# Dense expert tiles over 384 tokens in place of 416, 32 more tokens by indexed reads with four slots side by side on the partitions, and the residual reloaded in two halves

### What is the reference?

```python
def peer_block(xb, w_q, sub_keys, u_tab, v_tab):
    n = xb.shape[0]
    q = (xb @ w_q).reshape(n, PEER_HEADS, 2, PEER_HALF)
    s = jnp.einsum('nhpc,hpkc->nhpk', q, sub_keys.astype(q.dtype)).astype(jnp.float32)
    v1, i1 = lax.top_k(s[:, :, 0], PEER_TOPK)
    v2, i2 = lax.top_k(s[:, :, 1], PEER_TOPK)
    cand = (v1[..., :, None] + v2[..., None, :]).reshape(n, PEER_HEADS, PEER_TOPK * PEER_TOPK)
    cidx = (i1[..., :, None] * PEER_N_KEYS + i2[..., None, :]).reshape(n, PEER_HEADS, PEER_TOPK * PEER_TOPK)
    best, sel = lax.top_k(cand, PEER_TOPK)
    eidx = jnp.take_along_axis(cidx, sel, axis=-1)
    gate = jax.nn.softmax(best, axis=-1)
    u = jnp.take(u_tab, eidx, axis=0)
    hid = jax.nn.gelu(jnp.einsum('nd,nhkd->nhk', xb, u.astype(xb.dtype)).astype(jnp.float32))
    coef = (gate * hid).astype(xb.dtype)
    return jnp.einsum('nhk,nhkd->nd', coef, jnp.take(v_tab, eidx, axis=0).astype(xb.dtype))
```

### Which lines change?

- ND = 384. Rows, v tiles, coefficients, sums and `hid` all have 384 columns. NGT = 12 gate groups, so the gate rows are rows 24 to 71 (48).
- The tokens 384 to 415 (EXTRA = 32) get their picks by indexed reads too. Four slots of the 32 tokens lie side by side on the 128 partitions, so 128 slots take 32 reads. PICKS = 160 reads in each of `u` and `v`.
- For that, DVE makes a copy of the 32 tokens four times over (`hx`), PE turns it with 16 full float32 matmuls (`hTp` 5), and ACT copies it out into the tail columns of H (`htok_x`). Eight small DMAs on POOL bring the indices and gates of the 32 tokens to the partitions, ahead of the first `take_u`.
- `picked_by` is the new schedule: 2 dots in each of rows 21 to 23, 1.5 a row in the gate rows, and 82 dots over the 50 rows 72 to 121 (1.64 a row).
- In `one_hots` the four single comparisons (L2187) become one of 128x512.
- Ahead of the v tiles `x_mid` is reloaded by two DMAs. DVE waits for the first at tile 3 and for the second at tile 11.
- At the v tiles the extra slots come first, into a sum of their own, `ytok_x`; the 160 reads are spread over the 127 tiles. At the end PE folds the four slots together (16 matmuls of 32 columns), ahead of the transposes of the tail, and DVE and ACT handle one more block.

```diff
+TAIL, EXTRA = 128, 32
+T_AT = NT - TAIL
+ND = T_AT - EXTRA
+PICKS = TAIL + EXTRA
...
+        def picked_by(r):
+
+            if r < ROW_P:
+                return 0
+            if r < ROW_C:
+                return 2 * (r - ROW_P + 1)
+            at_c = 2 * (ROW_C - ROW_P)
+            if r < ROW_D:
+                return at_c + (r - ROW_C + 1) * 3 // 2
+            at_d = at_c + (ROW_D - ROW_C) * 3 // 2
+            rows_left = NKEY - 6 - ROW_D
+            return min(PICKS, at_d + -(-(r - ROW_D + 1) * (PICKS - at_d) // rows_left))
+
         def tail_slots(r):
-
-            if r < ROW_C:
-                return range(0)
-            if r < ROW_D:
-                return range((r - ROW_C) * 3 // 2, (r - ROW_C + 1) * 3 // 2)
-            done = 6 * NGT
-            return range(min(TAIL, done + (r - ROW_D) * 6 // 5), min(TAIL, done + (r - ROW_D + 1) * 6 // 5))
+            return range(picked_by(r - 1), picked_by(r))
...
             pool.wait_ge(pk["idx"], 1)
+            for n in range(4):
+                rows_n, cols_n = slice(EXTRA * n, EXTRA * (n + 1)), slice(EXTRA * n, EXTRA * (n + 1))
+                pool.dma_start(eidx_x[rows_n, :], x_idx[:, cols_n]).then_inc(pk["x_in"], 16)
+                pool.dma_start(gate_t[rows_n, TAIL:PICKS], slots[0:NS, 2, Q_EXTRA, cols_n]).then_inc(pk["x_in"], 16)
...
-            for r in range(ROW_C, NKEY):
-                for k in tail_slots(r + 1) if r > ROW_C else tail_two(r):
+            for r in range(ROW_P - 1, NKEY):
+                for k in tail_slots(r + 1):
                     take_u(k)
                 save_hid(r)
...
             pool.wait_ge(e_end, E_V)
-            pool.dma_start(Y, t["x_mid"]).then_inc(x_moved, 16)
+            pool.wait_ge(dotted, PICKS)
+            for half in range(2):
+                pool.dma_start(Y[:, 8 * half:8 * half + 8, :], t["x_mid"][:, 8 * half:8 * half + 8, :])\
+                    .then_inc((x_moved, x_late)[half], 16)
...
+                if r == ROW_C - 2:
+                    pe.wait_ge(pk["slTe"], 1)
+                    pe.wait_ge(h_made, 5)
+                    for k in range(KD):
+                        mm = nc.tensor.matmul(psum[:, 4 + k // 4, (k % 4) * P:(k % 4 + 1) * P],
+                                              hx[:, k, :], ident, start=True, stop=True)
+                    mm.then_inc(pk["hTp"], 1)
...
-            pe.wait_ge(tail_sum, TAIL)
-            pe.wait_ge(y_free, 8 * N_BLOCKS + 12)
+            pe.wait_ge(y_free, 8 * N_BLOCKS + 13)
+            pe.wait_ge(tail_sum, EXTRA)
+            for k in range(KD):
+                mm = nc.tensor.matmul(psum[:, 4, k * EXTRA:(k + 1) * EXTRA], ytok_x[:, k * P:(k + 1) * P], cst("fold"),
+                                      start=True, stop=True)
+            mm.then_inc(tail_T, 1)
+            pe.wait_ge(tail_sum, PICKS)
...
+                four = [P, 4, P]
+                nc.vector.tensor_tensor(oh[:, 1], iota.unsqueeze(1).to_broadcast(four),
+                                        slotT[:, 1, 4 * step:4 * step + 4].unsqueeze(2).to_broadcast(four),
+                                        ALU.is_equal)
                 for n in range(4):
                     tok = 4 * step + n
                     nc.vector.tensor_scalar(oh[:, 0, n], iota, slotT[:, 0, tok:tok + 1], slotT[:, 2, tok:tok + 1],
                                             ALU.is_equal, ALU.mult)
-                    nc.vector.tensor_scalar(oh[:, 1, n], iota, slotT[:, 1, tok:tok + 1], None, ALU.is_equal)
...
-                return range(m - 2 + min(m - 2, 2), m - 1 + min(m - 1, 2))
+                tiles_left, most = 8 * N_BLOCKS - 3, PICKS - 1
+                return range((m - 2) * most // tiles_left, (m - 1) * most // tiles_left)
...
                         if m == 3:
                             dve.wait_ge(x_moved, 48)
+                        if m == 11:
+                            dve.wait_ge(x_late, 16)
```

More of the change, by code:

```diff
@@ L89 @@
 ROW_B, ROW_C = 16, 24
+ROW_P = ROW_C - 3
 ROW_D = ROW_C + 4 * NGT
@@ L497, in program @@
         pk = {n: sem("peer_" + n) for n in
-              "keys_in qs s sev top gexp sl slT slTe eq g gev gfree hTp hTe idx".split()}
+              "keys_in qs s sev top gexp sl slT slTe eq g gev gfree hTp hTe idx x_in".split()}
+        x_idx = selu[0:NS].rearrange("p a q n -> p (a q n)")[:, 0:P]
+        eidx_x = tiu[:, 0, 0:EXTRA]
         hid, e = view(tmp, 0, 2, ND)
-        slotT, e = view(tmp, e, 3, 4 * P)
+        slotT, e = view(tmp, e, 3, ND)
         OH = []
@@ L519, in program @@
         Y = H[:, :, :]
-        dense_rows = [view(arena, 3 * D + b * ND, 1, ND)[0][:, 0, :] for b in range(3)]
-        dense_sq = view(arena, 3 * D + 3 * ND, 1, ND)[0][:, 0, :]
-        tail_sq, e = view(arena, BIG + 4 * CQ, KD, TAIL)
-        assert 4 * ND <= D and e <= BIG + OAB_N
+        ytok_x = view(arena, 3 * D, 1, D)[0][:, 0, :]
+        dense_rows = [view(arena, BIG + 4 * CQ + b * ND, 1, ND)[0][:, 0, :] for b in range(3)]
+        dense_sq, e = view(arena, BIG + 4 * CQ + 3 * ND, 1, ND)
+        dense_sq = dense_sq[:, 0, :]
+        assert e <= BIG + OAB_N
+        tail_sq, e = view(arena, 0, KD, PICKS)
+        assert e <= 2 * D
         SQ_DENSE = 1 + 2 * (KD - 2)
@@ L1237, in _ @@
                         gate_step(2 * q + g, i)
-            for r in range(ROW_D - 4, ROW_D):
-                row_tile(r + 16, r)
-                for g in range(2):
-                    gate_step(2 * (r - ROW_C) + g)
             with pe.Fori(0, (NKEY - ROW_D) // 4) as i:
@@ L2171, in _, with tail_dot @@
+            nc.vector.tensor_copy(gate_t[:, 0:TAIL], slots[:, 2, Q_TAIL, :])
             dve.drain()
-            nc.vector.tensor_copy(eidx[:, :], hid_t)
+            nc.vector.tensor_copy(eidx[:, :], hid_t[:, 0:TAIL])
+            nc.vector.tensor_copy(x_idx, coef_t[0:NS, 0:P])
             dve.drain().then_inc(pk["idx"], 1)
-            for r in range(ROW_B + 4, ROW_C - 1):
-                split_e(r + 17)
-            dve.wait_ge(pk["slTe"], 1)
-            split_e(ROW_C + 16)
+            def tail_dot(k):
+                dve.wait_ge(u_picked[k % 2], 16 * (k // 2 + 1))
+                if k < TAIL:
+                    row, token = pick_u[k % 2], Htok
+                else:
+                    row, token = pick_u[k % 2].rearrange("p (k n) -> p k n", k=KD), htok_x
+                nc.vector.scalar_tensor_tensor(out=row, in0=row, scalar=1.0, in1=token,
+                                               op0=ALU.mult, op1=ALU.mult, accum_out=hid_t[:, k:k + 1])\
+                    .then_inc(dotted, 1)
@@ new lines, in _ @@
+            for r in range(ROW_B + 4, ROW_C):
+                if r == ROW_C - 1:
+                    dve.wait_ge(pk["slTe"], 1)
+                split_e(r + 17)
+                if r == ROW_B + 4:
+                    four = [P, KD, 4, EXTRA]
+                    nc.vector.tensor_tensor(hx.rearrange("p k (s n) -> p k s n", s=4),
+                                            as_f32(h_hi[:, :, ND:T_AT]).unsqueeze(2).to_broadcast(four),
+                                            as_f32(h_lo[:, :, ND:T_AT]).unsqueeze(2).to_broadcast(four), ALU.add)\
+                        .then_inc(h_made, 1)
+                for k in tail_slots(r):
+                    tail_dot(k)
```

115 lines of the change are left out of this document (68 added, 47 removed).

### What did one profiled run look like?

How to read it: one execution, slowest core, us unless ns; L and a number is a source line. 1 busy time by engine, 2 the same in 40 slices (tenths; PEclk the granted TensorE clock), 3 DMA queues, 4 the chain that set the end, 5 groups by cost and what they waited for, 6 DMA issues and landing times.

```text
span 5287.7 us, 83626 instructions
## 1 busy us (share of the span) xinstructions
PE 5118.6 (97%) x36000; PEld 4943.1 (93%) x36000; DVE 3021.0 (57%) x4171; ACT 1619.9 (31%) x1782; POOL 555.1 (10%) x534
## 2 busy tenths in 40 slices
PE   7999999998998999999899999999999999999998
PEld 6999988888888999979899999999999999999998
DVE  5454544444445333223499788886553666666666
ACT  4443322223334222122222243333222222222222
POOL 0000000000000000000000023322221111111110
PEclk9999999999999999999999999999999999999999
DMA  6422322223323322222322378887775877877774
GB/s 235 155 101 98 113 83 76 82 76 120 103 101 123 133 103 80 88 96 80 121 100 105 113 299 308 311 310 300 274 283 217 299 280 267 286 274 278 276 273 177
DMA packets 257550, 951.28 MB, mean 180 GB/s; under 512 B 46464, under 2 KB 130560, under 8 KB 179456
## 3 DMA queue, kind: packets, MB, share of 16 engines
q1 hardware_dynamic: 181792, 552.11, 30.4%
q0 software_dynamic: 59360, 379.63, 19.0%
q10 hardware_dynamic: 16128, 15.60, 0.8%
HBM read 855.84 MB, written 91.43 MB: 179 GB/s over the span
## 4 chain that ended last, share of the span: by engine, by line
PE 84%; DVE 9%; issue 2%; ACT 2%; DVEq 2%; DMA 1%; ACTq 0%; POOL 0%; SPq 0%; POOLq 0%; PEldq 0%
PE psum L1265 21%; PE psum L1190 19%; PE psum L1080 11%; PE psum L886 10%; PE psum L858 7%; PE psum L1097 4%; PE psum L834 2%; PE psum L1229 2%; PE psum L819 1%; DVE e_lo L2019 1%; DMA ring<-in_v 1%; ACT f_hi L1313 1%; PE psum L1114 1%; PE psum L1148 1%; DVE e_lo L1706 1%
## 5 line engine op out<-in xcount | busy, mean ns | idle before, releaser
L2019 DVE TENSOR_TENSOR e_lo<-ring,e_hi 128x2048 fp32r<-128x2048 f32 x270 | 619.0, 2293 | 627.9 <-ACT e_hi L1511 614.5
L1511 ACT ACTIVATE e_hi<-ring 128x2048 fp32r<-128x2048 f32 x270 | 517.4, 1916 | 899.3 <-PE psum L1265 743.9
L1265 PE MATMUL psum<-c_hi,e_hi 128*128 128x416 f32 x2048 | 719.9, 351 | 14.7 <-DVE H L2237 9.9
L1265 PE MATMUL psum<-c_hi,e_lo 128*128 128x416 f32 x2048 | 723.8, 353 | 0.0
L1190 PE MATMUL psum<-h_hi,e_hi 128*128 128x416 f32 x2032 | 718.4, 354 | 5.4 <-DVE e_lo L2019 5.4
L1190 PE MATMUL psum<-h_hi,e_lo 128*128 128x416 f32 x2048 | 721.9, 352 | 0.0
L1265 PE MATMUL psum<-c_lo,e_hi 128*128 128x416 f32 x2048 | 716.0, 350 | 0.0
L1190 PE MATMUL psum<-h_lo,e_hi 128*128 128x416 f32 x2032 | 710.4, 350 | 0.0
L886 PE MATMUL psum<-p_hi,e_lo 128*128 128x272 f32 x1792 | 520.1, 290 | 0.0
L1265 PEld LDWEIGHTS psum<-c_hi,e_hi 128*128 128x128 f32 x2048 | 385.2, 188 | 22.3 <-issue 10.1
L1190 PEld LDWEIGHTS psum<-h_hi,e_hi 128*128 128x128 f32 x2032 | 381.6, 188 | 11.1 <-DVE e_lo L2019 7.6
(11 more groups left out here) (442 smaller groups left out, 10341.1 us busy)
## 6 DMA issues: line engine op xcount, KB each, us to landing
ring<-in_weights SPq DMA_DIRECT2D x200, 1024.0 KB, 4.9
ring<-in_uT SPq DMA_DIRECT2D x128, 1024.0 KB, 5.1
ring<-in_v SPq DMA_DIRECT2D x128, 1024.0 KB, 7.5
hid<-tmp POOLq DMA_DIRECT2D x128, 208.0 KB, 6.3
gates<-arena POOLq DMA_DIRECT2D x13, 2048.0 KB, 10.0
arena<-hid SPq DMA_DIRECT2D x32, 832.0 KB, 10.1
arena<-gates SPq DMA_DIRECT2D x32, 832.0 KB, 13.5
gate_in<-tmp ACTq DMA_DIRECT2D x64, 136.0 KB, 3.1
```

The source lines that it names most:

```text
L1265: mm = nc.tensor.matmul(psum[:, d, 0:ND], w, c[p // 2][:, 2 * (p % 2) + r, :], start=(first and r == 0 and j == 0), stop=(last and r == 1 ...
L1511: nc.scalar.activation(hi_slot(n, reg), e_raw[n % R], ACT.Copy).then_inc(w_rounded, 1)
L2019: nc.vector.tensor_tensor(e_lo[n % R], e_raw[n % R], as_f32(hi_slot(n, reg)), ALU.subtract)\
```

### How fast was the old version?

| | |
|---|---|
| median of 3 runs | 5288.85 us (5288.16 to 5289.03) |
| span of the profiled execution | 5287.7 us, 1.2 us under that median |
| mean granted TensorE clock | 0.989 |
| PE busy | 97% |
| weight loads (PEld) busy | 93% |
| DVE busy | 57% |
| ACT busy | 31% |
| POOL busy | 10% |
| moved by DMA | 951 MB |

### Faster or slower?

Change in run time: -2.5%.

| | before | after |
|---|---|---|
| median | 5288.86 us (5288.16 to 5289.03, 4 runs) | 5158.09 us (5151.60 to 5160.78, 4 runs) |
| ratio of the runs | | 0.9751, 95% interval 0.9737 to 0.9764 |
| span of the profiled execution | 5287.7 us | 5150.0 us |
| mean granted clock | 0.989 | 0.986 |
| PE, DVE, POOL busy | 97%, 57%, 10% | 96%, 61%, 14% |

A forecast was written before the change was run, and what follows sets the result against it. PE was taken as the main bound (84% of the chain), with DVE pacing the query stage and reads binding mildly behind it: -1 + 6 - 13 + 2 - 4 - 80 + 5 = -85, 5288.9 - 85 = 5204 us, range 5145 to 5262.

The forecast's parts named there:

- rival A: Rows 21 to 121: reads stay hidden and PE sets every row; -151 us, 5138 us; chance 0.20 (under 5165).
- Price of 32 columns: Row and v matmuls: 0.43 ns a column, so 32 columns save 0.65 us for a tile of 48 matmuls.
- Rows 0 to 20: Query stage: DVE holds the pace, so what PE saves becomes waits; -1 us.
- Rows 21 to 23: Rows ahead of the gates: extra matmuls and late reads outweigh PE's saving; +6 us (bounds +1 to +14).
- Gate rows: Rows 24 to 71: read waits hold DVE's loop at about 10.60 us, above PE's 10.20; -13 us (bounds -32, +11).
- Rows 72 to 121: Behind the gates: two-buffer reads of 8.7 us give 5.64 us a dot, 9.25 us a row; +2 us (bounds -40, +48).
- v tiles: The 128 v tiles: PE keeps the pace, 83 us saved, less start wait and late coefficients; -80 us (bounds -82, -66).
- the start stall: At v tile 4, which waits for a ring load: 2 us of the saving become wait.
- End: After the v tiles: later final sums and an extra block, folding matmuls under the sums; +5 us (bounds +1, +9).
- Rival B: Rows 21 to 121: DMA engines fill up and reads stretch, 10.3 us giving 5332 us; chance 0.05 for slower.
- Rival C: Half-way stretch: reads near 9.4 us, 0.35 us more a dot, -29 us, 5260 us; chance 0.11.

The follow-up runs named there:

- the third buffer: The changed kernel with the residual reloaded in one transfer, plus a third buffer for indexed reads of u from slot 80 on, behind the gate rows: 5148.23 us.
- the spaced reads: Against the kernel with the third buffer, v reads 1 to 3 and the residual's second half wait for v tiles to end: 5146.27 us.

### Why was the prediction right and where it was wrong?

The sign, and the range of 5145 to 5262 us, held. The size was 46 us short: 5158 lies in the band that the prediction gave to rival A (under 5165, chance 0.20) and not in the forecast's (0.60). That it lies nearer to A (5138) than to the forecast (5204) is in part luck: 16 us of it are v tiles, which neither had. In rows 24 to 121, where the two differ, the forecast had -11 us and A -72; -44.5 was measured, half-way. By the prediction's own steps:

- **Price of 32 columns: right.** 0.64 us a tile for 0.65: 9.07 to 8.43 us a row, and 82.7 us over 128 v tiles in the run with only the columns changed, where 83 stood.
- **Rows 0 to 20: right.** -1.9 us for -1; a query trip stayed at DVE's 45.7 us.
- **Rows 21 to 23: +1.1 for +6.** The reads were late for all six dots of those rows, by 0.9 to 3.3 us, but the 11.7 us that DVE waited lay beside PE's rows and the 16 extra matmuls (row 23 took 12.0 us, rows 21 and 22 9.5 and 9.4). Where the lateness turned up is row 25: 10.5 us in the profiled execution of the change, but 17.1 to 19.6 in eight of the eleven traces with its picks (14.3 behind a row 24 of 11.3 in a ninth). In the trace of the third buffer DVE waited up to 6.3 us for a read there, and PE for DVE. That would account for the other runs of the changed kernel being 5 to 9 us over the profiled one, but they left no trace, so this isn't shown. Nor is what makes the read at row 25 late.
- **Gate rows: the step that failed.** "a dot that waits for its read wins nothing by that" put DVE's loop at 10.60 us and the saving at -13. It was -31.4, with rows at PE's 10.21 (by the traces with a long row 25, some -24). Over a row of 1.5 dots a pair of buffers had 13.6 us for a dot, a hand-over and a read, some 11 us, so most reads were in time. The waits come in bunches, once in four rows, with the 2 MB write of `gates`. In the kernel before, 36 of the 78 reads in these rows overlapped such a write and took 10.6 us in the middle, and 44 of the 50.2 us of waits stand behind them; the other 42 took 8.0 us. In the changed kernel it is 33 reads of 10.3 us with nearly all of the waits, and 39 of 7.7 us with 1.4 us. DVE waited at these places because it was early. Adding the waits to its busy time counted slack as work. The two runs with more comparisons show it: waits of 39.4, 22.5 and 12.8 us as the work grew, and only the last slowed the rows.
- **Rows 72 to 121: the mechanism was right, a size was off.** The chain through two buffers did bind, and the formula (dot + hand-over + read) / 2 held: with the 7.7 us measured it gives 5.14 us a dot, and 1.64 dots a row make 8.43, PE's pace to a hundredth. I had taken 8.7 us for the read, between the 9.0 of the gate rows and the values of this stage. The term was 1 us too large. The bound was therefore only grazed, for 9.8 us over 41 rows, and 17 more were lost at two spots that the prediction didn't have: rows 74 and 75, and rows 119 and 120 behind the coefficient loads on SP's queue, which the edit of those loads removed.
- **v tiles: -96 for -80.** Columns -83 as forecast; the start stall shrank by 0.8 us where I had it 2 us longer. The term that was missing is the layout of the rows, worth 13 us in the v groups: going from 416 to 384 floats also changed how far apart the rows lie. The coefficients weren't late. The stall costs more than PE's gap of 9.25 us: the eight tiles behind it took 69.45 us for 66.83, with a mean granted clock of 0.64 from 4070 to 4080 us, and 1.00 from 4080 us on.
- **End: +6.5 for +5.** The folding matmuls, said to lie under the sums, weren't under them: PE stood 3.1 us for DVE's sums, then took 6.2 us for the fold, and DVE waited 0.8 us. Moving the fold gave 1.2 us back.

The last point in the profile after: PE's wait at the end (5110 to 5135 us), then, from DVE's timeline, the adds behind the fold and the first transposes.

```profile
PE psum L1318 <- DVE H L2311: 3.1, 1, 3.1
```

```profile
5123.37 0.69 DVE L2360 TENSOR_TENSOR H<-H,psum 128x512 f32<-128x512 f32 x1 [0.77 <-PE psum L1318]
5124.28 0.69 DVE L2365 TENSOR_TENSOR H<-H,psum 128x512 f32<-128x512 f32 x1 [0.22 <-PE psum L1323]
```

DVE stands idle for PE in front of both adds, and in front of none of the sums before them. Rival B (reads stretched by full engines) fell: with three buffers the reads did stretch, by 1.2 us or so, and cost nothing, since three were under way at a time. Rival C had them near 9.4 us with two buffers; they took 7.7. Rival A was right for the gate rows, and in rows 78 to 118 to within a quarter of a microsecond a row; at rows 74, 75, 119 and 120 it wasn't. The rule of thumb in the prediction that set the HBM limit at about 358 GB/s (the Trainium skill, "DMA: Bandwidth & Descriptors") would have forbidden next to nothing here: 352 GB/s were moved at PE's pace behind the gates, and shorter stretches went past it. Another page of the Trainium skill, "Perfetto Trace Analysis", section "Engine Utilization", says that on trn2 a core working alone can exceed that share and is bounded by its 16 DMA engines at about 435 GB/s; the 20 us stretches at the start of the v tiles, at 395 to 416 GB/s with the DMA share at 1.0 (in the runs with the third buffer and with the spaced reads), are consistent with that.

Left open: the 8 us at rows 74 and 75. They stand beside the write of the last gates and reads of 11.6 to 13.6 us, as the waits in the gate rows do, and no kernel was made that moves the write. Open as well: why rows 416 floats apart are slower to read than rows 384 apart. Other distances weren't tried, nor rows of 384 floats that start off the multiples of 256 bytes.

### What carries over to other kernels?

Before a wait is added to an engine's work to give its loop, ask whether the engine waits only because it is early. Such a wait shrinks when the engine gets more work, and one kernel with more work on that engine tells the two apart. Waits in a cycle longer than the loop (here every fourth row, with a bulky write) are a sign of it. Price a buffered chain as (use + hand-over + transfer) / buffers against the bound's pace, and when the two are within a few per cent, add a buffer rather than shorten the use. Look at what stands in front of a just-in-time load on its own queue: four bulky loads issued at the wrong moment cost 8 us here, and nothing two or three ring loads later.
